# Differences of output weights computed beside the recurrent stage instead of beside attention

## The chip, the core and the metric

One NeuronCore of a Trainium2 chip runs the whole program. The metric is the device time of one execution in microseconds (us), lower is better. The engines are named as in the profile: PE (TensorE), ACT (ScalarE), DVE (VectorE), POOL (GpSimd) and SP (SyncE, which only issues transfers here). Each engine works through its own instructions in order and meets the others at semaphores: a waiting instruction holds back all that stands behind it on its engine.

## The reference

A hybrid decoder layer on 1024 tokens of width 2048, all in float32:

```python
h = _rmsnorm(x, norm_g[l])
proj = jnp.einsum('bsd,de->bse', h, w_in[l])
xa, ga, q, ckv, gb, qi, ki, wi = jnp.split(proj, IN_SPLITS, axis=-1)
ya = _rglru_branch(xa, ...) * jax.nn.silu(ga)      # 8 blocks of 128 channels, a linear recurrence over tokens
yb = _dsa_branch(q, ckv, qi, ki, wi, ...) * jax.nn.silu(gb)   # 8 heads, each query keeps 256 keys
y = jnp.concatenate([ya, yb], axis=-1)
x = x + jnp.einsum('bse,ed->bsd', y, w_out[l])
return _rmsnorm(x, final_norm_g)
```

The last product, y (1024 x 2048) times w_out (2048 x 2048), is the one that the change prepares for.

## The kernel before

Float32 products are built from a high and a low part of each operand: three matmuls (low*high, high*low, high*high) stand for one. The work has five stages: norm and transposition of x, the index scores, the recurrent stage (8 blocks g), the projections and top-k rounds for attention (8 heads), attention itself (8 heads), and the output product.

**The weight pipeline.** Until attention the weights of w_in come in tiles of 2048 x 128, in four pieces j of 128 x 512 each. A piece goes through one set of buffers: SP loads w_raw[j] (`weights`, L599, waits until the last tile's piece j is cut, w_lo_s), POOL multiplies it by the norm's gain (L910), ACT rounds it to the high part (`high`, L1006, L1011; waits for PE to be done with the last tile's piece), POOL subtracts to get the low part (`low`, L906, L912), and PE multiplies. A tile is 96 matmuls of 128 x 512 for PE.

**The recurrent stage.** The loop over g has two tiles a turn: A (the branch's input) and B (its gate). PE does tile A, tile B, then 12 matmuls for the gates. ACT's order in a turn is (`lru`, L1110): pieces 0 and 1 of tile B, y_hi of the block before (L1108), pieces 2 and 3 of B, xc from tile A's result, the four pieces of the next tile A (L1124), and then, when PE has the gates, a chain of sigmoids, tanh, exp, square and root with three table loads (L1127 to L1138). DVE has the taps of the convolution, two rounds of top-k for the attention stage, and the end of the recurrence, whose last product (L1880) is the block's y. POOL's order is the four pieces of A, the four of B, then y_lo of the block before (`low_y`, L915, L918). SP's order is

```python
            with sp.Fori(1, G) as g:
                lru_loads(g)          # eight pieces, tiles A and B
                gate_loads(g)
                y_stores(g - 1)       # waits for y_hi_s, then for y_lo_s
```

so the loads of the next turn's tile A stand behind the wait for y_lo (L670). The next block's sigmoids overwrite the buffers of y and wait for these stores.

**The output product** is done by Winograd's variant of Strassen's scheme, with seven products in place of eight of quarter matrices. Four of its weight matrices are chained differences of the quarters of w_out: b12-b11, b22-b12, b22-(b12-b11), and that minus b21 turned round. They are written to DRAM (t_d) and read back by the output stage. Before the change they are made during attention: unit u of 16 covers 128 rows and 512 of 1024 columns. SP loads four pieces of 128 x 512 (`t_load`, L761, L764), POOL makes four differences, each waiting for the one before (`differences`, L937 to L947), SP waits for them, stores four pieces (`t_store`, L767, L770), waits until the stores have landed (L771) and loads the next unit but one. Two sets of buffers (tw, L583) lie in space that attention leaves free.

**SP's queue in attention** (`head_loads`, L778) is one list by head: key weights, two t_store calls, the first half of the next head's queries (`q_loads`, L734, L736, wait for lg_mm), the bias (L741), values, y (L745), one t_store, the second half of the queries. PE's logits (L1547) wait for these queries. POOL's queue has the gates' loads (`gate_loads`, L956, L961) between the differences.

After the last recurrent block, two tiles of the projection for attention (T_ATT, T_ATT + 1) run through the same pipeline with the last y_lo behind them; then PE transposes wuk (L1501), whose load SP issued before (L692).

Of the kernel before, what the change touches and what calls it, by code (L numbers as in the profile page):

```python
# [30 lines left out]
P = 128  # L31
# [64 lines left out]
UNITS_T = 2 * KH  # L96
# [63 lines left out]
def layer(nc, a, out):  # L160
# [18 lines left out]
    with ctx:  # L179
# [130 lines left out]
        mask_at = 4 * (3 * PIECES * PK * P + SCORED + 6 * S + 2 * P)  # L310
        pu = ExitStack()
# [271 lines left out]
        tw = [[t[:, KT - 2 + s, k * OC:(k + 1) * OC] for t in (plain_hi, plain_lo) for k in range(2)] for s in range(2)]  # L583
# [5 lines left out]
        def w_rows(c0, n):  # L589

            v = w_in.rearrange("(j k p) e -> j p k e", j=PIECES, p=P)
            return [v[j, :, :, ds(c0, n)] for j in range(PIECES)]
# [5 lines left out]
        def _(sp):  # L598
            def weights(t, c0, n=P):  # L599

                for j, src in enumerate(w_rows(c0, n)):
                    sp.wait_ge(w_lo_s, 4 * t + j + 1)
                    sp.dma_start(w_raw[:, j, :, 0:n], src).then_inc(w_in_s[j], 16)
# [49 lines left out]
            def lru_loads(g):  # L653
                weights(T_LRU + 2 * g, COL_XA + g * P)
                weights(T_LRU + 1 + 2 * g, COL_GA + g * P)
# [17 lines left out]
            with sp.Fori(1, G) as g:  # L673
                lru_loads(g)
                gate_loads(g)
                y_stores(g - 1)
# [14 lines left out]
            att_loads(0)  # L691
            sp.dma_start(wuk[:, :, :], a["w_uk"][0].rearrange("h d c -> d h c")).then_inc(wuk_in, 16)  # L692
            y_stores(G - 1)

            att_loads(1)
# [65 lines left out]
            def t_load(u):  # L761
                m, p = u // 2, u % 2
                for n, (k0, e0) in enumerate(((0, 0), (0, NHALF), (KH, 0), (KH, NHALF))):
                    sp.dma_start(tw[u % 2][n], w_out[(k0 + m) * P:(k0 + m + 1) * P, e0 + p * OC:e0 + (p + 1) * OC]  # L764
                                 ).then_inc(t_in[u % 2], 16)

            def t_store(u):  # L767
                sp.wait_ge(t_sub, 4 * u + 4)
                for n, i in enumerate((0, 3, 1, 2)):
                    sp.dma_start(t_d[n, u % 2, u // 2], tw[u % 2][i]).then_inc(t_st, 16)  # L770
                sp.wait_ge(t_st, 64 * u + 64)  # L771
                if u + 2 < UNITS_T:
                    t_load(u + 2)

            t_load(0)
            t_load(1)

            def head_loads(h):  # L778

                sp.wait_ge(k_mm_s, 2 * h + 2)  # L780
                wk_loads(h + 1)
                for u in (3 * h - 2, 3 * h - 1):
                    if 0 < u < UNITS_T:
                        t_store(u)
                sp.wait_ge(lg_mm, 8 * h + 4)
                q_loads(h + 1, 0)
                if h > 0:
                    sp.wait_ge(lg_used, 8 * h)
                tb_load(h + 1)
                if h % 2 == 0 and h < NH - 2:  # L790
                    sp.wait_ge(v_mm_s, 2 * h + 4)
                    wv_loads(h // 2 + 1)
                if h < G - CT:
                    y_loads(h, y_ld)
                if 3 * h < UNITS_T:
                    t_store(3 * h)
                sp.wait_ge(lg_mm, 8 * h + 8)
                q_loads(h + 1, 1)
# [70 lines left out]
        def _(pool):  # L869
# [36 lines left out]
            def low(t):  # L906
                for j in range(PIECES):
                    part = w_raw[:, j, :, :]
                    pool.wait_ge(w_in_s[j], 16 * t + 16)
                    nc.gpsimd.tensor_tensor(part, part, gain(j, P), ALU.mult).then_inc(w_g_s, 1)  # L910
                    pool.wait_ge(w_hi_s, 4 * t + j + 1)
                    nc.gpsimd.tensor_tensor(w_lo[:, j, :, :], part, w_hi[:, j, :, :].bitcast(F32), ALU.subtract  # L912
                                            ).then_inc(w_lo_s, 1)

# [7 lines left out]
            with pool.Fori(1, G) as g:  # L922
                low(g * 2 + T_LRU)
                low(g * 2 + (T_LRU + 1))
                low_y(g - 1)
            low(T_ATT)
            low(T_ATT + 1)
# [8 lines left out]

            def differences(u):  # L937

                b11, b12, b21, b22 = tw[u % 2]
                pool.wait_ge(t_in[u % 2], 64 * (u // 2) + 64)  # L940
                nc.gpsimd.tensor_tensor(b11, b12, b11, ALU.subtract).then_inc(t_sub, 1)
                pool.wait_ge(t_sub, 4 * u + 1)
                nc.gpsimd.tensor_tensor(b12, b22, b12, ALU.subtract).then_inc(t_sub, 1)
                pool.wait_ge(t_sub, 4 * u + 2)
                nc.gpsimd.tensor_tensor(b22, b22, b11, ALU.subtract).then_inc(t_sub, 1)
                pool.wait_ge(t_sub, 4 * u + 3)
                nc.gpsimd.tensor_tensor(b21, b22, b21, ALU.subtract).then_inc(t_sub, 1)  # L947
# [8 lines left out]
            def gate_loads(h, last=False):  # L956
                for r in range(4):
# [5 lines left out]
                    if r > 0 and 3 * h + r - 1 < UNITS_T:  # L963
                        differences(3 * h + r - 1)
# [710 lines left out]
        def _(dve):  # L1675
# [291 lines left out]
            def cut_y(h, r):  # L1967

                tok = slice(2 * r * P, 2 * (r + 1) * P)
                if h == NH - 2 and r == 0:  # L1970
                    dve.wait_ge(t_st, 64 * UNITS_T)
# [231 lines left out]
```

## Time and profile before

| What | Value |
|---|---|
| median of 3 runs | 1529.29 us (1528.16 to 1529.73) |
| the profiled execution, device time | 1528.59 us |
| its span, first to last instruction | 1526.5 us |
| mean granted TensorE clock | 0.986 of full speed |
| PE busy | 1451.6 us, 95% of the span |
| DVE, ACT, POOL busy | 1077.2, 635.9, 738.1 us |

The span is the stretch between the first and the last instruction; the device time has 2.1 us around it. The page cuts the span into 40 slices of 38.2 us, with a digit of busy tenths each:

```profile
PE   8999999999999999999999999887777999999996
...
POOL 4354555344565555454444443444443155556580
PEclk9999999999999999999999999999899999999998
DMA  8222111112222212345422223677777463344366
```

The recurrent stage is slices 8 to 16 (about 301 to 655 us), attention slices 25 to 31 (about 965 to 1225 us). A "busy" PE row says that a matmul was in flight.

### The profile page before, as it was taken

The page shows a single profiled execution, that of the slowest core. Times are in us where ns is not written, and L with a number is a line of the kernel's source. Part 1 is how long each engine was busy: PE and PEld are TensorE (multiplying, and loading weights), DVE is VectorE, ACT ScalarE, POOL GpSimd, SP SyncE. Part 2 cuts the span into 40 slices and gives each one's busy share as a digit, 9 for nine tenths or more (in the row PEclk, how much of TensorE's full clock was granted, in tenths as well). Part 3 has the DMA queues.
Part 4 walks back from the last instruction along what each step waited for, and adds up shares of the span by engine and source line. Part 5 has one row for each costly group of instructions (what it writes and reads, how often), then busy time and mean ns, then how long its engine had stood idle before and what let it go on. Part 6 is the DMA issues. An engine that isn't in the chain of part 4 may idle for free.

```text
span 1526.5 us, 21103 instructions
## 1 busy us (share of the span) xinstructions
PE 1451.6 (95%) x7320; PEld 1287.7 (84%) x7320; DVE 1077.2 (71%) x1704; ACT 635.9 (42%) x917; POOL 738.1 (48%) x573
## 2 busy tenths in 40 slices
PE   8999999999999999999999999887777999999996
PEld 7899999888888888888888888776666888888885
DVE  6477666588777788876555556586566883799956
ACT  7345555444434444422111111443333543453563
POOL 4354555344565555454444443444443155556580
PEclk9999999999999999999999999999899999999998
DMA  8222111112222212345422223677777463344366
GB/s 282 76 56 76 49 41 48 30 48 87 86 76 73 78 45 86 96 147 164 136 77 94 92 89 111 209 248 258 247 257 251 138 204 103 101 156 158 103 226 264
DMA packets 163014, 197.14 MB, mean 129 GB/s; under 512 B 12566, under 2 KB 109960, under 8 KB 161928
## 3 DMA queue, kind: packets, MB, share of 16 engines
q1 hardware_dynamic: 161416, 192.15, 39.1%
q0 software_dynamic: 1536, 4.20, 0.8%
q8 instruction: 35, 0.57, 0.2%
q14 instruction: 27, 0.22, 0.0%
HBM read 141.26 MB, written 55.05 MB: 129 GB/s over the span
## 4 chain that ended last, share of the span: by engine, by line
PE 78%; DMA 9%; SPq 5%; DVE 4%; issue 1%; ACT 1%; POOL 1%; DVEq 0%; ACTq 0%
PE ps L1335 17%; PE ps L1336 17%; PE ps L1337 17%; DMA t_dram<-plain_lo 7%; PE ps L1584 5%; PE ps L1586 5%; PE ps L1585 5%; PE ps L1455 2%; PE ps L1457 2%; SPq L770 2%; SPq L764 2%; DMA wo_raw<-in_w_out 1%; PE ps L1574 1%; PE ps L1347 1%; DVE rt L2108 1%
## 5 line engine op out<-in xcount | busy, mean ns | idle before, releaser
L1335 PE MATMUL ps<-hT_hi,w_lo 128*128 128x512 f32 (+1 forms) x1344 | 496.4, 369 | 0.0
L1337 PE MATMUL ps<-hT_hi,w_hi 128*128 128x512 f32 (+1 forms) x1344 | 495.8, 369 | 0.0
L1336 PE MATMUL ps<-hT_lo,w_hi 128*128 128x512 f32 (+1 forms) x1344 | 495.8, 369 | 0.0
L912 POOL TENSOR_TENSOR w_lo<-w_raw,w_hi 128x512 fp32r<-128x512 f32 x168 | 235.5, 1402 | 429.6 <-ACT w_hi L1011 429.6
L1335 PEld LDWEIGHTS ps<-hT_hi,w_lo 128*128 128x128 f32 x1344 | 254.1, 189 | 29.8
L1336 PEld LDWEIGHTS ps<-hT_lo,w_hi 128*128 128x128 f32 x1344 | 254.1, 189 | 29.6
L1337 PEld LDWEIGHTS ps<-hT_hi,w_hi 128*128 128x128 f32 x1344 | 254.0, 189 | 29.2
L1011 ACT ACTIVATE w_hi<-w_raw 128x512 fp32r<-128x512 f32 x168 | 105.6, 629 | 405.2 <-PE ps L1337 251.2
L910 POOL TENSOR_TENSOR w_raw<-w_raw,g_col 128x512 f32<-128x512 f32 x168 | 210.3, 1252 | 36.2 <-DMA w_raw<-in_w_in 36.2
L953 POOL TENSOR_TENSOR wo_lo<-wo_raw,wo_hi 128x512 fp32r<-128x512 f32 x104 | 151.6, 1460 | 112.9 <-ACT wo_hi L1215 112.8
L1848 DVE MATCH_REPLACE8 scores<-top,scores 128x384 f32<-128x384 f32 (+2 forms) x192 | 165.8, 876 | 0.0
L1584 PE MATMUL ps<-wo_hi,hT_lo 128*128 128x512 f32 x416 | 158.1, 380 | 0.4 <-POOL wo_lo L953 0.3
L1585 PE MATMUL ps<-wo_lo,hT_hi 128*128 128x512 f32 x416 | 157.7, 379 | 0.0
L1586 PE MATMUL ps<-wo_hi,hT_hi 128*128 128x512 f32 x416 | 157.7, 379 | 0.0
L1843 DVE MAX8 top<-scores 128x8 f32<-128x384 f32 (+2 forms) x192 | 155.2, 877 | 0.7
L1818 DVE SCALAR_TENSOR_TENSOR scores<-relu,w_nat,scores 128x384 f32<-128x384 f32 (+2 forms) x96 | 104.5, 1096 | 63.0 <-ACT relu L1086 63.0
L1215 ACT ACTIVATE wo_hi<-wo_raw 128x512 fp32r<-128x512 f32 x104 | 90.8, 876 | 113.6 <-PE ps L1586 107.9
L1086 ACT ACTIVATE relu<-ps 128x384 f32<-128x384 f32 (+2 forms) x96 | 72.8, 758 | 65.2 <-PE ps L1457 63.6
L1886 DVE TENSOR_TENSOR ig<-ps,ig 128x1024 f32<-128x1024 f32 x8 | 9.8, 1224 | 116.5 <-ACT ig L1165 116.5
L1584 PEld LDWEIGHTS ps<-wo_hi,hT_lo 128*128 128x128 f32 x416 | 78.6, 189 | 12.5 <-issue 1.5
L1586 PEld LDWEIGHTS ps<-wo_hi,hT_hi 128*128 128x128 f32 x416 | 78.6, 189 | 11.1
L1585 PEld LDWEIGHTS ps<-wo_lo,hT_hi 128*128 128x128 f32 x416 | 78.6, 189 | 11.0
(244 smaller groups left out, 2168.1 us busy)
## 6 DMA issues: line engine op xcount, KB each, us to landing
w_raw<-in_w_in SPq DMA_DIRECT2D x168, 256.0 KB, 2.8
wo_raw<-t_dram SPq DMA_DIRECT2D x64, 256.0 KB, 2.6
wo_raw<-in_w_out SPq DMA_DIRECT2D x48, 256.0 KB, 3.3
xin<-in_x SPq DMA_DIRECT2D x8, 1024.0 KB, 6.8
plain_hi<-in_w_out SPq DMA_DIRECT2D x32, 256.0 KB, 3.4
plain_lo<-in_w_out SPq DMA_DIRECT2D x32, 256.0 KB, 5.1
t_dram<-plain_hi SPq DMA_DIRECT2D x32, 256.0 KB, 6.1
t_dram<-plain_lo SPq DMA_DIRECT2D x32, 256.0 KB, 6.6
```

The lines of the kernel that those rows point to most:

```text
L910: nc.gpsimd.tensor_tensor(part, part, gain(j, P), ALU.mult).then_inc(w_g_s, 1)
L912: nc.gpsimd.tensor_tensor(w_lo[:, j, :, :], part, w_hi[:, j, :, :].bitcast(F32), ALU.subtract).then_inc(w_lo_s, 1)
L953: nc.gpsimd.tensor_tensor(halves(lo), parted_out(wo_raw[r % 4][:, :]), halves(hi).bitcast(F32), ALU.subtract).then_inc(wo_lo_s, 1)
L1011: nc.scalar.activation(w_hi[:, j, :, :], w_raw[:, j, :, :], ACT.Copy).then_inc(w_hi_s, 1)
L1335: nc.tensor.matmul(o, wlo, hi, start=(kt == 0), stop=False)
L1336: nc.tensor.matmul(o, whi, lo, start=False, stop=False)
L1337: return nc.tensor.matmul(o, whi, hi, start=False, stop=(kt == KT - 1))
L1584: nc.tensor.matmul(o, hT_lo[:, s0 + m, tok], whi, start=(m == 0), stop=False)
L1585: nc.tensor.matmul(o, hT_hi[:, s0 + m, tok], wlo, start=False, stop=False)
L1586: return nc.tensor.matmul(o, hT_hi[:, s0 + m, tok], whi, start=False, stop=(m == KH - 1))
L1843: found = step.did(nc.vector.max(top8[:, q, :], scores[:, off(q):off(q) + (q + 1) * P]))
L1848: marked = step.did(nc.vector.match_replace(left, top8[:, q, :], left, TAKEN))
```

## The change

The differences move from attention to the recurrent stage. The eight buffers are now 128 x 256 (TC = 256 columns) in space that only attention's mask uses later, in two sets s; a unit is 128 rows m and 256 columns (p, s), 32 units in all, four in each turn g of the loop (m = g - 1), the last four beside the tiles T_ATT and T_ATT + 1. POOL makes two differences ahead of each of pieces 1, 2 and 3 of a tile, and two behind piece 3. SP's list has the four loads, four stores and the wait for their landing of each unit between the weight pieces; `y_stores` stays last in the turn, and the gates' loads come before the last unit's load. The load of wuk, whose buffer lies over the new ones, moves behind the last store and y_stores(G - 1). In attention, t_load, t_store, the differences on POOL and DVE's wait for t_st are gone.

```diff
-UNITS_T = 2 * KH
+TC = OC // 2
...
+        tw = [[alloc(pu)(f"tw{s}{i}", [P, TC])[:, :] for i in range(4)] for s in range(2)]
...
-            def weights(t, c0, n=P):
-                for j, src in enumerate(w_rows(c0, n)):
+            def weights(t, c0, n=P, js=range(PIECES)):
+                for j in js:
+                    src = w_rows(c0, n)[j]
...
-            with sp.Fori(1, G) as g:
-                lru_loads(g)
-                gate_loads(g)
-                y_stores(g - 1)
+            w_k = w_out.rearrange("(k p) e -> k p e", p=P)
+            def t_load(m, p, s):
+                for n, (k0, e0) in enumerate(((0, 0), (0, NHALF), (KH, 0), (KH, NHALF))):
+                    at = e0 + p * OC + s * TC
+                    sp.dma_start(tw[s][n], w_k[ds(m + k0, 1), :, at:at + TC].rearrange("o p e -> (o p) e")
+                                 ).then_inc(t_in[s], 16)
+            def t_store(m, p, s):
+                sp.wait_ge(t_sub, m * 16 + (8 * p + 4 * s + 4))
+                for n, i in enumerate((0, 3, 1, 2)):
+                    sp.dma_start(t_d[n, p, ds(m, 1), :, s * TC:(s + 1) * TC].rearrange("o p e -> (o p) e"), tw[s][i]
+                                 ).then_inc(t_st, 16)
+            def t_stored(m, p, s):
+                sp.wait_ge(t_st, m * 256 + (128 * p + 64 * s + 64))
+            def w_pair(g, t, c_a, c_b, first=False, last=False):
+                weights(t, c_a, js=range(2))
+                if not first:
+                    t_store(g - 2, 1, 0)
+                weights(t, c_a, js=[2])
+                if not first:
+                    t_stored(g - 2, 1, 0)
+                t_load(g - 1, 0, 0)
+                weights(t, c_a, js=[3])
+                if not first:
+                    t_store(g - 2, 1, 1)
+                weights(t + 1, c_b, js=[0])
+                if not first:
+                    t_stored(g - 2, 1, 1)
+                t_load(g - 1, 0, 1)
+                weights(t + 1, c_b, js=[1])
+                t_store(g - 1, 0, 0)
+                weights(t + 1, c_b, js=[2])
+                t_stored(g - 1, 0, 0)
+                t_load(g - 1, 1, 0)
+                weights(t + 1, c_b, js=[3])
+                t_store(g - 1, 0, 1)
+                if not last:
+                    gate_loads(g)
+                t_stored(g - 1, 0, 1)
+                t_load(g - 1, 1, 1)
+                if not last:
+                    y_stores(g - 1)
+            w_pair(1, T_LRU + 2, COL_XA + P, COL_GA + P, first=True)
+            with sp.Fori(2, G) as g:
+                w_pair(g, g * 2 + T_LRU, g * P + COL_XA, g * P + COL_GA)
...
-            att_loads(0)
+            w_pair(G, T_ATT, COL_Q, COL_GB, last=True)
+            weights(T_ATT + 2, COL_Q + P, js=range(2))
+            t_store(G - 1, 1, 0)
+            weights(T_ATT + 2, COL_Q + P, js=range(2, PIECES))
+            t_store(G - 1, 1, 1)
+            y_stores(G - 1)
+            t_stored(G - 1, 1, 1)
             sp.dma_start(wuk[:, :, :], a["w_uk"][0].rearrange("h d c -> d h c")).then_inc(wuk_in, 16)
-            y_stores(G - 1)
-            att_loads(1)
+            weights(T_ATT + 3, COL_GB + P)
...
-                for u in (3 * h - 2, 3 * h - 1):
-                    if 0 < u < UNITS_T:
-                        t_store(u)
...
-                if 3 * h < UNITS_T:
-                    t_store(3 * h)
...
+            def difference(m, p, s, k):
+                b11, b12, b21, b22 = tw[s]
+                before = m * 16 + (8 * p + 4 * s + k)
+                if k == 0:
+                    pool.wait_ge(t_in[s], m * 128 + (64 * p + 64))
+                else:
+                    pool.wait_ge(t_sub, before)
+                to, x0, x1 = ((b11, b12, b11), (b12, b22, b12), (b22, b22, b11), (b21, b22, b21))[k]
+                nc.gpsimd.tensor_tensor(to, x0, x1, ALU.subtract).then_inc(t_sub, 1)
-            def low(t):
+            def low(t, m=None, p=0):
                 for j in range(PIECES):
+                    if j > 0 and m is not None:
+                        for k in range(2):
+                            difference(m, p, (j - 1) // 2, (j - 1) % 2 * 2 + k)
                     part = w_raw[:, j, :, :]
...
+                if m is not None:
+                    for k in range(2, 4):
+                        difference(m, p, 1, k)
...
-                low(g * 2 + T_LRU)
-                low(g * 2 + (T_LRU + 1))
+                low(g * 2 + T_LRU, g - 1, 0)
+                low(g * 2 + (T_LRU + 1), g - 1, 1)
                 low_y(g - 1)
-            low(T_ATT)
-            low(T_ATT + 1)
+            low(T_ATT, G - 1, 0)
+            low(T_ATT + 1, G - 1, 1)
...
-                    if r > 0 and 3 * h + r - 1 < UNITS_T:
-                        differences(3 * h + r - 1)
...
-                if h == NH - 2 and r == 0:
-                    dve.wait_ge(t_st, 64 * UNITS_T)
```

## Rows read from the trace of the kernel before

**Rows 1.** The page, the chain that ended last: shares of the span by line

```profile
PE ps L1335 17%; PE ps L1336 17%; PE ps L1337 17%; DMA t_dram<-plain_lo 7%; PE ps L1584 5%; PE ps L1586 5%; PE ps L1585 5%; PE ps L1455 2%; PE ps L1457 2%; SPq L770 2%; SPq L764 2%; DMA wo_raw<-in_w_out 1%; PE ps L1574 1%; PE ps L1347 1%; D
```

**Rows 2.** Waits of the queue on SP, 960 to 1185: us in total, times, longest

```profile
SPq L764 <- DMA t_dram<-plain_lo: 89.9, 14, 8.1
```

**Rows 3.** Waits of PE, 960 to 1226: us in total, times, longest

```profile
PE ps L1547 <- DMA q_lo<-q_lo_dram: 35.3, 8, 7.9
PE ps L1512 <- DVE yf L1965: 9.5, 5, 2.6
PE ps L1555 <- DVE prob_sb L1958: 7.4, 8, 2.7
```

**Rows 4.** Stretches: us; busy PE, PEld, DVE, ACT, POOL; PEclk; DMA share; GB/s

```profile
449.00:492.00 43.00, 43.00 (x201) 37.66 (x200) 35.12 (x53) 19.57 (x22) 23.69 (x17) 1.00 0.24 75
...
983.00:1175.00 192.00, 146.22 (x821) 128.60 (x820) 128.29 (x342) 75.93 (x155) 90.36 (x82) 0.91 0.77 254
1175.00:1225.00 50.00, 45.17 (x270) 39.57 (x269) 38.09 (x115) 26.39 (x51) 8.55 (x11) 1.00 0.51 170
...
1070.00:1080.00 10.00, 3.45 (x14) 3.45 (x15) 2.20 (x10) 0.92 (x3) 4.54 (x4) 0.55 0.87 270
```

**Rows 5.** Timeline of SP's queue in the second head: start, us, what

```profile
1032.49 0.43 SPq L736 DMA_DIRECT2D q_lo<-q_lo_dram  x1
```

**Rows 6.** Timeline of POOL, one turn of the recurrent loop: start, us, what [idle before]

```profile
443.44 1.84 POOL L910 TENSOR_TENSOR w_raw<-w_raw,g_col 128x512 f32<-128x512 f32 x1 [3.89 <-DMA w_raw<-in_w_in]
...
449.21 1.28 POOL L912 TENSOR_TENSOR w_lo<-w_raw,w_hi 128x512 fp32r<-128x512 f32 x1 [0.82 <-ACT w_hi L1011]
...
455.41 1.28 POOL L912 TENSOR_TENSOR w_lo<-w_raw,w_hi 128x512 fp32r<-128x512 f32 x1 [0.82 <-ACT w_hi L1011]
...
467.62 1.28 POOL L912 TENSOR_TENSOR w_lo<-w_raw,w_hi 128x512 fp32r<-128x512 f32 x1 [9.94 <-ACT w_hi L1011]
468.86 2.02 POOL L910 TENSOR_TENSOR w_raw<-w_raw,g_col 128x512 f32<-128x512 f32 x1
...
481.23 2.38 POOL L918 TENSOR_TENSOR y_lo<-sg,y_hi 128x1024 fp32r<-128x1024 f32 x1
```

**Rows 7.** Timeline of SP's queue, the same turn

```profile
439.58 0.35 SPq L671 DMA_DIRECT2D y_lo_dram<-y_lo  x1
440.49 16.74 SPq L603 DMA_DIRECT2D w_raw<-in_w_in  x8
...
483.63 0.36 SPq L671 DMA_DIRECT2D y_lo_dram<-y_lo  x1
```

**Rows 8.** Timeline of ACT, the same turn

```profile
455.74 1.28 ACT L1127 ACT_TABLE_LOAD   x1 [0.41 <-PE ps L1485]
...
466.93 0.61 ACT L1011 ACTIVATE w_hi<-w_raw 128x512 fp32r<-128x512 f32 x1
...
475.22 1.06 ACT L1108 ACTIVATE y_hi<-sg 128x1024 fp32r<-128x1024 f32 x1 [3.60 <-DVE sg L1880]
```

**Rows 9.** Timeline of POOL, two differences of the first unit

```profile
976.59 1.27 POOL L943 TENSOR_TENSOR plain_hi<-plain_lo,plain_hi 128x512 f32<-128x512 f32 x1
977.94 1.27 POOL L945 TENSOR_TENSOR plain_lo<-plain_lo,plain_hi 128x512 f32<-128x512 f32 x1
```

**Rows 10.** The page, DMA issues: count, KB each, median us from issue to landing

```profile
t_dram<-plain_lo SPq DMA_DIRECT2D x32, 256.0 KB, 6.6
...
y_hi_dram<-y_hi SPq DMA_DIRECT2D x8, 512.0 KB, 2.6
...
wuk<-in_w_uk SPq DMA_DIRECT2D x1, 1024.0 KB, 5.4
```

**Rows 11.** Timeline of POOL, the first and the last of the eight y_lo

```profile
347.68 2.38 POOL L918 TENSOR_TENSOR y_lo<-sg,y_hi 128x1024 fp32r<-128x1024 f32 x1
...
657.18 2.38 POOL L918 TENSOR_TENSOR y_lo<-sg,y_hi 128x1024 fp32r<-128x1024 f32 x1
```

**Rows 12.** Instructions that read wuk: ns min/median/max, first and last start

```profile
L1501 PE MATMUL ps<-ident,wuk x16: 272/272/273, 672.9 to 674.6; 128*128 128x128 f32 x16
```

More of the change, by code:

```diff
@@ L310, in layer @@
         mask_at = 4 * (3 * PIECES * PK * P + SCORED + 6 * S + 2 * P)
+        pu = ExitStack()
+        tw = [[alloc(pu)(f"tw{s}{i}", [P, TC])[:, :] for i in range(4)] for s in range(2)]
+        pu.close()
         pu = ExitStack()
@@ L582, in layer @@
         x12 = [plain_lo[:, KH + 2 * q:KH + 2 * q + 2, NT:S] for q in range(NQ)]
-        tw = [[t[:, KT - 2 + s, k * OC:(k + 1) * OC] for t in (plain_hi, plain_lo) for k in range(2)] for s in range(2)]
         c11_back = [plain_hi[:, KH + 2 * q:KH + 2 * q + 2, NT:S] for q in range(NQ)]
@@ L759, in _ @@
             sp.wait_ge(w_used, 4 * (TILES - 1) + G // PK + 4)
[L761 to L776, printed above, removed]
             def head_loads(h):
@@ L935, in _ @@
             pool.wait_ge(gate_st, 16 * (NH + 1))
[L937 to L947, printed above, removed]
             def low_out(c, m):
```

## The prediction

> **What bounds the kernel now.** I read the chain that ended last first. Three quarters of it is PE's matmuls, but 7% is one kind of transfer, the stores of differences, with 2% each for SP issuing them and their loads [rows 1]. So in attention time hangs on SP's list. Next, SP's waits there: before reloading, SP stands 89.9 us for stores to land [rows 2], and the second half of the next queries stands behind (its issue in the second head: [rows 5]). Then PE's waits: 35.3 us in 8 waits for those queries, 9.5 for gated outputs and 7.4 for probabilities [rows 3]. Last, the stretches [rows 4]: in 983 to 1175 PE is busy 146.2 of 192 us at a mean granted clock of 0.91, with the DMA engines at 0.77; in 1175 to 1225, with the differences done, it is busy 45.2 of 50 at 1.00. One recurrent turn instead has PE busy all of its 43 us. There a matmul was always in flight, which says nothing yet of how near the others are.
>
> To see that, I followed one turn on the other queues. It is a ring. POOL ends y_lo (481.23 + 2.38 = 483.6; a turn earlier 439.6) [rows 6]; only then does SP issue its store and, behind it, the next tile A's pieces (439.58, 440.49) [rows 7]; POOL waits 3.89 us for the first and cuts four, 3.1 us each by the two w_lo at 449.21 and 455.41 [rows 6]; ACT rounds the fourth and then runs its sigmoid chain from 455.74, at whose end it rounds tile B's first piece at 466.93 [rows 8]; POOL cuts it at 467.62, then three more, then makes the next y_lo at 481.23 [rows 6]. The period is 483.63 - 439.58 = 44.05 us [rows 7]. In all of it the only wait for PE is 0.41 us, ahead of the sigmoids [rows 8]. So the ring needs 43.6 us by itself, beside PE's 44.05. **POOL looks half idle here (23.7 us of 43 [rows 4]), yet what it does stands in a ring with 0.4 us to spare.** Of its idle time only the 9.94 us ahead of 467.62, while ACT runs its chain, are free [rows 6].
>
> **The cost in the recurrent stage.** A difference of 128 x 256: 512 columns take 1.28 us and 1024 take 2.38 [rows 6], so 512 more cost 1.10; 256 columns are then 1.28 - 0.55 = 0.73. Each waits for the one before; two starts 1.35 apart at 1.27 of work [rows 9] give 0.08 for that. A pair is 1.6 us. I bound the pair between 1.3 (half of 1.28 each, no handover) and 3.0 (both at the rate of the gain multiplication at 468.86, 2.02 us where DVE's end of the recurrence runs beside it [rows 6]). I take 1.6, since all but one pair lie outside that stretch.
>
> Tile A: three pairs stand ahead of its fourth piece, 4.8 us; the fourth pair, behind it, falls into the free 9.94 us and costs nothing. The first pair also waits for its load. With y_lo's end as zero: two weight issues until 1.8; four stores at some 0.47 each (an issue is 0.43 [rows 5]) until 3.7; their landing 2.6 after the last issue as y's stores do in this stage [rows 10], 5.9; four loads until 7.8, the last, issued at 7.3, landed by 10.1, with 2.8 taken for it (a weight piece issued at 440.49 [rows 7] is used at 443.44 [rows 6]). POOL is done with piece 0 at 7.8, so it waits 2.3 us. Bounds for that: 0 if the transfers are quicker by 1 each, 10 if each takes the 6.6 that the stores took among attention's transfers [rows 10]; the value near the recurrent stage's own row is taken. Together 7.1 us, less PE's 0.41: 6.7.
>
> Where only a page has the price: the Trainium skill, "DMA: Bandwidth & Descriptors", section "Anatomy of one DMA — SWDGE (gpsimd) path", gives a transfer as 2.0 us plus bytes over 436 GB/s. It is fitted on another queue; by it 128 KB land in 2.3 us (an estimate), the wait would be 1.5 us and the sum below 6 us smaller.
>
> Tile B: all four pairs stand between its first piece and y_lo, because y_lo is last: 6.4 us. One of them meets the slow stretch and costs 1.4 more, but pushes a slow multiplication (2.02 against about 1.0) out of it, so I leave 6.4. y_hi is no new limit: ACT gets y at 475.22 [rows 8], 6.7 later in the new order is 481.9, before POOL asks for B's third piece.
>
> A turn: 44.05 + 6.7 + 6.4 = 57.15 us, **13.1 more**. PE's own 44 us are no longer the bound. There are eight y_lo, first at 347.68 and last at 657.18 [rows 11], so seven full turns: 91.7 us. The turn ahead of the first y_lo has no store to wait for and ACT waits for PE there anyway; it pays tile B's 6.4 and part of tile A's, 8 us (bounds 6.4 and 13). Given back at the end: PE read wuk at 672.9 [rows 12], 13.3 us behind the last y_lo (657.18 + 2.38 = 659.6). Now wuk's load is issued some 2.9 us after y_lo and lands 5.4 later [rows 10], so PE can go on 8.3 behind it: 5.0 back. Sum: 91.7 + 8 - 5.0 = **94.7 us lost**. The 128 issues of each kind that SP now makes (0.47 each) sit in its waits for w_lo; the loads of gates, now later, have about 10 us. Bounds, from a turn longer by 10 (pairs of 1.3, no wait for loads) to one longer by 16.5 (some pairs slowed, loads at 5): 72 and 119.
>
> **The gain in attention.** 35.3 us of waits for queries go, since SP then issues both halves as soon as their buffer is free, most of a head early. The low clock goes too: 146.2 x 0.09 = 13 us at most, and part of it lay beside waits; I take 8. What is late next: DVE, busy 128.3 of the 192, and its probabilities and gated outputs (16.9 us of PE's waits now [rows 3]), which I expect to grow by about 3. Gain 40 us; bounds 28 and 52, the latter if nothing takes the waits' place. As a check, the last stretch's 90% busy would make the 146 - 8 us into 153 in place of 192, a gain of 39. The transfers themselves, DVE's removed wait and POOL's free queue in attention are worth nothing more; PE had no wait on them.
>
> **Sum.** +94.7 - 40 = +55. The profiled execution took 1528.6 us, 0.7 less than the median of 1529.3; it becomes 1583.6, and I give 1584.
>
> **Rivals.**
> *The ring opens and the differences are hidden.* If POOL's idle time could take them, as its 23.7 of 43 us suggest [rows 4], the stage would keep 44.05 a turn and only attention's gain would be left: 1529 - 40 = 1489, faster. It decides at one place: whether anything but y_lo's end sets when SP issues tile A's first piece. Against it: 0.02 us between the two (483.61 [rows 6], 483.63 [rows 7]). Chance 0.09.
> *Half hidden.* The ring is lengthened by some 6 us a turn, if ACT's chain or the slow stretch gives time back that I count as fixed: +48 - 40, 1537. Chance 0.06.
> *Worse by transfers, or no gain in attention.* Stores and loads that land as in attention (6.6 us) make the first wait 10 us, not 2.3: a turn is 7.7 longer, 54 in all, 1638; or DVE takes up the place of the queries and only 20 are gained, 1604; half of each, 1618. For it: nothing in the recurrent stage, where DMA share is 0.24 [rows 4]. Chance 0.10.
> *The clock.* With about 13 us of idle PE in a turn its granted clock may fall to 1.2 GHz for stretches; 1070 to 1080 shows 0.55 after a wait for queries of this size [rows 4]. If it fell for good, PE's 44 us would be 88 and the stage 44 x 7 = 308 us longer, some 1797 in all. If it falls for 10 us a turn, PE's tiles end 5 us later, which the ring doesn't feel. Chance of the first 0.03.
> A rule of the skill beside these: "GPSIMD Engine Reference", "Specifications", says that GpSimd's way to SBUF contends with VectorE instructions that have two SBUF inputs. The row at 468.86 agrees (2.02 us); by the rule alone the pairs beside DVE's single-input max and replace keep 1.6.
>
> **How the numbers follow.** My forecast, 1556 to 1611 with its bounds (72 - 44 = +28, and 119 - 36 = +83, opposite ends of both terms taken as unlikely together), has 0.72. The range 1545 to 1618 adds the inner part of the worse case and little of the half-hidden one; it leaves out the hidden case, the clock and the outer part of the worse, some 0.2. A measurement of this kernel can tell 0.2% (3 us) from no change. Faster: 0.09 and a little of the half-hidden, 0.10. Same 0.03. Slower 0.87.
>
> **What the new profile should show.** A period of 57 us between y_lo rows in place of 44; POOL waiting some 2 us for tw's load ahead of a turn's first difference; PE idle some 13 us a turn, named by waits for w_lo; differences of 0.73 us. In attention: no wait of PE for q_lo, SP idle on lg_mm, a clock near 1.00. I am wrong in the recurrent part if turns stay near 44, and in attention if its length falls by less than 28 us.

## The result and the profile after

| | before | after |
|---|---|---|
| median | 1529.37 us (1528.16 to 1529.73, 4 runs) | 1567.05 us (1566.64 to 1567.75, 4 runs) |
| ratio, after to before | | 1.0248 (95% interval 1.0231 to 1.0266) |
| profiled execution, span | 1528.6, 1526.5 us | 1567.2, 1565.4 us |
| first key matmul of attention starts | 964.8 us | 1067.8 us (103.0 later) |
| attention, from there to the start of its last read-out matmul | 260.2 us | 196.3 us (63.9 less) |

The change is slower by 37.7 us, inside the range and on the side that was forecast, 17 us less than forecast. The table gives the balance: 103.0 lost ahead of attention, 63.9 won in it. That leaves 39.1, where the two profiled executions differ by 38.6.

**The recurrent stage.** The first fence has the eight y_lo and the differences of the kernel after, in the view of one line or tile and in the groups by line; min/median/max are in ns, and the two times are the first and last start.

```profile
L966 POOL TENSOR_TENSOR y_lo<-sg,y_hi x8: 2370/2375/2386, 356.7 to 763.4; 128x1024 fp32r<-128x1024 f32 x8
...
L946 POOL TENSOR_TENSOR tw<-tw 128x256 f32<-128x256 f32 x128 | 116.2, 908 | 30.6 <-DMA tw<-in_w_out 25.6
```

A turn is (763.4 - 356.7) / 7 = 58.1 us, where [rows 11] give 44.2. The next fence is POOL's timeline in one turn of the kernel after: start, duration, the idle time ahead and its releaser in brackets.

```profile
472.99 2.38 POOL L966 TENSOR_TENSOR y_lo<-sg,y_hi 128x1024 fp32r<-128x1024 f32 x1
479.92 1.04 POOL L955 TENSOR_TENSOR w_raw<-w_raw,g_col 128x512 f32<-128x512 f32 x1 [4.56 <-DMA w_raw<-in_w_in]
481.79 1.26 POOL L957 TENSOR_TENSOR w_lo<-w_raw,w_hi 128x512 fp32r<-128x512 f32 x1 [0.82 <-ACT w_hi L1045]
486.23 1.54 POOL L946 TENSOR_TENSOR tw<-tw 128x256 f32<-128x256 f32 x2 [3.18 <-DMA tw<-in_w_out]
487.72 1.04 POOL L955 TENSOR_TENSOR w_raw<-w_raw,g_col 128x512 f32<-128x512 f32 x1
...
510.56 1.26 POOL L957 TENSOR_TENSOR w_lo<-w_raw,w_hi 128x512 fp32r<-128x512 f32 x1 [8.04 <-ACT w_hi L1045]
511.78 4.38 POOL L946 TENSOR_TENSOR tw<-tw 128x256 f32<-128x256 f32 x2
516.12 2.02 POOL L955 TENSOR_TENSOR w_raw<-w_raw,g_col 128x512 f32<-128x512 f32 x1
518.95 1.27 POOL L957 TENSOR_TENSOR w_lo<-w_raw,w_hi 128x512 fp32r<-128x512 f32 x1 [0.82 <-ACT w_hi L1045]
520.18 1.53 POOL L946 TENSOR_TENSOR tw<-tw 128x256 f32<-128x256 f32 x2
...
530.85 2.37 POOL L966 TENSOR_TENSOR y_lo<-sg,y_hi 128x1024 fp32r<-128x1024 f32 x1
```

This is the ring of [rows 6] with the differences in it. The head of the ring is still y_lo: SP issues its store 0.02 us behind y_lo's end, and behind that the weights, stores and loads, as the same turn's timeline of SP's queue shows. The last line is ACT's, its table load ahead of the sigmoids:

```profile
475.39 0.36 SPq L674 DMA_DIRECT2D y_lo_dram<-y_lo  x1
476.40 1.05 SPq L606 DMA_DIRECT2D w_raw<-in_w_in  x2
477.75 1.96 SPq L687 DMA_DIRECT2D t_dram<-tw  x4
479.96 0.41 SPq L606 DMA_DIRECT2D w_raw<-in_w_in  x1
482.18 1.91 SPq L681 DMA_DIRECT2D tw<-in_w_out  x4
...
498.69 1.28 ACT L1161 ACT_TABLE_LOAD   x1
```

Pairs cost 1.54 us, but the first one of tile B, beside the end of DVE's recurrence, costs 4.38. POOL stands 3.18 us for the operands that SP loads only at 482.18; over the seven turns this wait is 3.2 to 4.3 us, 3.7 in the mean (25.6 / 7). ACT's table load for the sigmoids, 16.1 us behind y_lo's end before [rows 6, 8], is now 23.3 behind (498.69); from the chain's end (w_lo at 510.56) to y_lo it is 20.3 us, where it was 13.6.

What PE pays for it, in the waits of PE and the stretches of the kernel after (busy time of PE, PEld, DVE, ACT and POOL with their counts, then granted clock, DMA share, GB/s):

```profile
PE ps L1369 <- POOL w_lo L957: 61.2, 27, 5.2
PE ps L1535 <- DMA wuk<-in_w_uk: 4.4, 1, 4.4
PE ps L1589 <- DVE prob_sb L1992: 2.9, 9, 1.0
...
476.00:534.00 58.00, 48.89 (x207) 40.63 (x206) 35.25 (x52) 20.19 (x23) 35.72 (x33) 0.94 0.42 129
766.00:780.00 14.00, 9.58 (x40) 8.32 (x39) 11.70 (x22) 6.04 (x8) 9.84 (x9) 0.76 0.72 224
...
1068.00:1264.00 196.00, 192.63 (x1194) 172.36 (x1193) 154.51 (x494) 113.89 (x230) 21.66 (x35) 1.00 0.43 141
```

In the recurrent turn (the row of 476 to 534) PE is idle 9 of 58 us, not the 13 that were forecast. It is busy for 48.9 us, at a clock of 0.94, where a turn took 44 before.

**Attention.** The last row above is all of attention: PE is busy 192.6 of 196 us at a clock of 1.00, and of the 52.2 us of waits in [rows 3] 2.9 are left. The same view of the kernel before, over its attention, shows both parts of the gain:

```profile
965.00:1225.00 260.00, 207.17 (x1196) 182.39 (x1195) 179.48 (x494) 113.84 (x230) 105.30 (x99) 0.93 0.71 236
```

Waits give back 52.2 - 2.9 = 49.3 us. The same matmuls take 207.2 - 192.6 = 14.5 us less at the higher clock; together 63.8. DVE too is busy 25 us less with the same 494 instructions. The groups of DVE show where (mean ns of one is the second number behind the bar); before, in 983 to 1160:

```profile
L1958 DVE TENSOR_SCALAR prob_sb<-prob_sb,sums 128x768 f32<-128x768 f32 (+7 forms) x40 | 27.4, 686 | 1.4
...
L1975 DVE TENSOR_TENSOR hT_lo<-yf,hT_hi 128x256 fp32r<-128x256 f32 x20 | 16.7, 834 | 0.7
L1974 DVE CAST hT_hi<-yf 128x256 fp32r<-128x256 f32 x20 | 11.6, 582 | 0.2
L1965 DVE TENSOR_TENSOR yf<-ps,gate 128x256 f32<-128x256 f32 x20 | 8.4, 419 | 3.4 <-DMA gate<-gate_dram 2.7 <-PE ps L1574 0.6
```

and after, in 1085 to 1262:

```profile
L1992 DVE TENSOR_SCALAR prob_sb<-prob_sb,sums 128x768 f32<-128x768 f32 (+7 forms) x59 | 32.7, 554 | 2.1
...
L2007 DVE TENSOR_TENSOR hT_lo<-yf,hT_hi 128x256 fp32r<-128x256 f32 x31 | 13.2, 425 | 1.1
L1999 DVE TENSOR_TENSOR yf<-ps,gate 128x256 f32<-128x256 f32 x31 | 13.0, 420 | 2.2 <-PE ps L1608 1.8
...
L2006 DVE CAST hT_hi<-yf 128x256 fp32r<-128x256 f32 x31 | 9.0, 290 | 0.2
```

The scaling of prob_sb, hT_lo and hT_hi read SBUF alone and were slower while POOL subtracted; yf, which reads one operand from PSUM (ps), was not (419 and 420 ns). The line of prob_sb mixes eight widths, in nearly equal numbers before and after; of one width, 896 columns, the mean fell from 1340 to 686 ns. Experiment 2 shows that it is POOL's work, and not the transfers beside it, that made them slow.

### The profile page after: what moved, and what is told of

Its sections match the earlier page's. It is cut to its first block, busy times and chain, and to the rows that moved or that the text cites. A ratio compares the mean times of both kernels' runs of the same rounds, so it can differ in the third digit from the quotient of the medians.

```text
span 1565.4 us, 21790 instructions
## 1 busy us (share of the span) xinstructions
PE 1472.5 (94%) x7320; PEld 1294.9 (83%) x7320; DVE 1045.1 (67%) x1704; ACT 635.3 (41%) x917; POOL 745.5 (48%) x637
## 4 chain that ended last, share of the span: by engine, by line
PE 44%; issue 25%; POOL 23%; DVE 3%; DMA 3%; ACT 2%; SPq 1%; POOLq 0%; ACTq 0%; DVEq 0%
POOL w_raw L955 8%; POOL tw L946 7%; PE ps L1369 6%; PE ps L1371 6%; PE ps L1370 6%; POOL w_lo L957 6%; PE ps L1618 5%; PE ps L1619 5%; PE ps L1620 5%; PE ps L1608 4%; PE ps L1589 2%; POOL y_lo L966 1%; DMA wo_raw<-in_w_out 1%; DVE rt L2140 1%; PE ps L1583 1%
## 5 line engine op out<-in xcount | busy, mean ns | idle before, releaser
L1369 PE MATMUL ps<-hT_hi,w_lo 128*128 128x512 f32 (+1 forms) x1344 | 509.2, 379 | 61.2 <-POOL w_lo L957 61.2
L1370 PE MATMUL ps<-hT_lo,w_hi 128*128 128x512 f32 (+1 forms) x1344 | 504.8, 376 | 0.0
L1371 PE MATMUL ps<-hT_hi,w_hi 128*128 128x512 f32 (+1 forms) x1344 | 504.3, 375 | 0.0
L957 POOL TENSOR_TENSOR w_lo<-w_raw,w_hi 128x512 fp32r<-128x512 f32 x168 | 225.9, 1345 | 407.3 <-ACT w_hi L1045 407.3
L1371 PEld LDWEIGHTS ps<-hT_hi,w_hi 128*128 128x128 f32 x1344 | 259.4, 193 | 31.7
L1370 PEld LDWEIGHTS ps<-hT_lo,w_hi 128*128 128x128 f32 x1344 | 259.8, 193 | 31.0
L955 POOL TENSOR_TENSOR w_raw<-w_raw,g_col 128x512 f32<-128x512 f32 x168 | 198.6, 1182 | 39.3 <-DMA w_raw<-in_w_in 39.3
L946 POOL TENSOR_TENSOR tw<-tw 128x256 f32<-128x256 f32 x128 | 116.2, 908 | 30.6 <-DMA tw<-in_w_out 25.6
L1120 ACT ACTIVATE relu<-ps 128x384 f32<-128x384 f32 (+2 forms) x96 | 72.9, 759 | 65.1 <-PE ps L1491 63.8
L997 POOL DMA_DIRECT2D gate<-gate_dram x32 | 17.8, 555 | 167.6 <-DVE yf L1999 159.1
L1892 DVE SCALAR_TENSOR_TENSOR xc<-ps,par_t,xc 128x1023 f32<-128x1023 f32 (+2 forms) x24 | 30.8, 1282 | 88.0 <-ACT xc L1151 85.7
```

Of the source, the lines that this page charges most:

```text
L946: nc.gpsimd.tensor_tensor(to, x0, x1, ALU.subtract).then_inc(t_sub, 1)
L1369: nc.tensor.matmul(o, wlo, hi, start=(kt == 0), stop=False)
L1370: nc.tensor.matmul(o, whi, lo, start=False, stop=False)
L1371: return nc.tensor.matmul(o, whi, hi, start=False, stop=(kt == KT - 1))
```

## The experiments

In most of them the time of interest is that of one part: *turn* is the mean distance between y_lo rows, *attention* runs from the first key matmul to the last read-out matmul, as in the table. (Some expectations have 260.7 and 196.2 us for the 260.2 and 196.3 of the table, with an end read a little differently.) Except for 9 and 11 each experiment is a single run; the runs of the kernel before that were made beside them took 1524.1 to 1531.5 us, so a difference of a few us in the time of a run says little.

**1. Without differences: what both kernels carry.**

```diff
-            t_load(0)
-            t_load(1)
...
-                        t_store(u)
...
-                        differences(3 * h + r - 1)
```

> The kernel before without any differences: the product reads quarters of w_out in place of the four difference matrices, and neither SP nor POOL has anything of them. It leaves that part of the computation out. If attention's gain of 64.5 us in the changed kernel (260.7 to 196.2 us from the first key matmul to its end) comes from the differences being gone from attention and from nothing else, attention is 196 us here, the recurrent turns stay at 44.05, and the run takes 1528.6 - 64.5 = 1464 us. If part of the gain came from something else in the changed kernel, it is above 1475.

1464.26 us, attention 196.4, as expected. PE's waits and the clock in it are those of the kernel after. The 196.4 us are the floor of attention, and all differences together cost the kernel before 65 us.

**2. The differences' transfers and SP's waits, but no subtractions on POOL** (on the kernel before; leaves the subtractions out).

```diff
-                sp.wait_ge(t_sub, 4 * u + 4)
+                sp.wait_ge(t_in[u % 2], 64 * (u // 2) + 64)
...
-                        differences(3 * h + r - 1)
```

> The kernel before with all of the differences' loads, stores and SP's waits for landing, but without POOL's subtractions (what is stored is what was loaded; that part is left out). Theory 1, everything hangs on SP's list: PE's waits for queries stay near 35 us, a little less because a round is 5.4 us shorter, attention 245 to 258 us. Theory 2, POOL's two-input work slows DVE: DVE's scaling of probabilities falls from 692 to about 543 ns a piece, its low part of y from 719 to 425, and attention shortens by 15 us or more with PE's waits for DVE gone, even where those for queries stay.

1523.94 us, attention 255.7: only 4.5 less, as theory 1 has it. Of theory 2 the durations hold, and the gain does not. DVE's instructions are fast again (its product with sums 523 ns in 983 to 1160), and PE waits as long, now for the queries nearly alone. Waits of PE in attention:

```profile
PE ps L1545 <- DMA q_lo<-q_lo_dram: 41.4, 10, 7.1
PE ps L1553 <- DVE prob_sb L1956: 1.4, 3, 1.0
```

**3. SP does not stand behind its own stores** (on the kernel before, nothing left out): the wait for landing and the next load move to the next call.

```diff
             def t_store(u):
+                if u > 0:
+                    sp.wait_ge(t_st, 64 * u)
+                    if u + 1 < UNITS_T:
+                        t_load(u + 1)
...
-                sp.wait_ge(t_st, 64 * u + 64)
-                if u + 2 < UNITS_T:
-                    t_load(u + 2)
```

> The kernel before with the same differences in attention, but SP issues the stores of a unit and goes on; the wait for their landing and the next load come at the next unit's call. Theory 1: queries are in time, PE's 35 us of waits for them go, the clock rises, attention 205 to 215 us and the run near 1480. Theory 2 (traffic: at a DMA share of 0.76 the transfers themselves are late): PE still waits 20 us or more for queries, attention 240 or more, the run above 1505.

1501.39 us, attention 232.0: 28 us won, not the 45 to 55 expected. No wait for queries is left. DVE takes its place:

```profile
PE ps L1556 <- DVE prob_sb L1959: 18.1, 12, 3.5
PE ps L1535 <- DVE yf L1966: 4.6, 4, 2.6
PE ps L1513 <- DVE yf L1966: 3.1, 2, 2.4
```

SP's wait for landings is down from 89.9 [rows 2] to 41.5 us, not to zero; two of the three calls of a head stand back to back in its list, so the wait of the second has nothing ahead of it to hide behind.

**4. Experiments 2 and 3 together** (leaves the subtractions out). The transfers stay, and SP stands 51.6 us for landings.

> The kernel before with SP's standing wait taken out as in the run without the standing wait, and GpSimd's subtractions of the differences left out as well; the transfers of w_out and of the differences' operands stay. It leaves the differences out. If the standing queue and GpSimd's work are the two causes of the slow attention, this cell of the two by two comes to 196 to 205 us of attention and a run of 1464 to 1473. If the traffic itself costs time, the attention stays at 215 us or more and the run at 1483 or more.

1491.87 us, attention 224.4. The first theory, two causes that add, fell: 28.0 us over the floor were still there, as PE's waits for q_lo (17.7 us) and a clock of 0.93 in 983 to 1160. Either the transfers themselves were the cost, or SP's remaining standing.

**5. All of that traffic, SP never standing.** Loads go to buffers that no store reads; stores read two pieces that are loaded once (7 of 8 transfers of a unit stay). The lines of code are against experiment 4.

```diff
+                if u > 1:
+                    sp.wait_ge(t_in[u % 2], 48 * (u // 2))
...
-                if u > 0:
-                    sp.wait_ge(t_st, 64 * u)
-                    if u + 1 < UNITS_T:
-                        t_load(u + 1)
...
+                if u > 0 and u + 1 < UNITS_T:
+                    t_load(u + 1)
...
-                    sp.dma_start(t_d[n, u % 2, u // 2], tw[u % 2][i]).then_inc(t_st, 16)
+                    sp.dma_start(t_d[n, u % 2, u // 2], tw[n % 2][3]).then_inc(t_st, 16)
```

> The run with only the transfers left, changed so that SP never has a reason to stand for a store: each unit loads three pieces of w_out, not four, into buffers that no store reads, and its four stores read two pieces that are loaded once. It leaves the differences out, and moves 7 of the 8 transfers of a unit. Two theories of the 28.0 us by which the attention of the run with only transfers (224.4 us) is longer than that without any differences (196.4). If it is the transfers' load on the DMA engines, 7/8 of it stays: attention about 221 us, run about 1488. If it is SP's remaining standing of 51.6 us ahead of the next queries, it goes: attention 196 to 201 us, run 1464 to 1469.

1465.53 us, attention 196.3: the floor. In 983 to 1160, the stretch of this kernel

```profile
983.00:1160.00 177.00, 174.06 (x1074) 155.51 (x1073) 143.43 (x457) 101.95 (x206) 19.18 (x32) 1.00 0.83 298
```

and of the one without differences

```profile
983.00:1160.00 177.00, 174.06 (x1072) 155.42 (x1071) 141.57 (x451) 100.91 (x204) 20.41 (x33) 1.00 0.42 142
```

are the same to PE, at a DMA share of 0.83 against 0.42. So 7/8 of the transfers cost PE nothing here, and the 28 us of experiment 4 were SP's standing.

**6. The same with POOL's four subtractions of a unit put back**, on the three pieces it loads (against experiment 5; leaves the differences out).

```diff
-                    sp.wait_ge(t_in[u % 2], 48 * (u // 2))
+                    sp.wait_ge(t_sub, 4 * u - 4)
...
+                a1, a2, a3 = tw[u % 2][:3]
+                pool.wait_ge(t_in[u % 2], 48 * (u // 2) + 48)
+                nc.gpsimd.tensor_tensor(a1, a2, a1, ALU.subtract).then_inc(t_sub, 1)
...
+                        differences(3 * h + r - 1)
```

> The run in which SP never stands for a store (attention 196.3 us, run 1465.5) with GpSimd's four subtractions of a unit put back, on the three pieces that each unit loads; SP reloads them when the subtractions of a unit before are done. It leaves the differences out as that one does. It holds GpSimd's work and the transfers beside attention with SP seldom standing. If GpSimd's work slows VectorE enough to put it on the path, as the 25.8 us of PE's waits for VectorE in the run without the standing wait suggest, attention is 215 to 222 us and the run 1484 to 1491. If those waits came from SP's lateness and the slower VectorE has room, attention is 196 to 202 us and the run 1465 to 1471.

1506.31 us, attention 238.8: 42.5 over experiment 5, more than the upper end of either forecast. Waits of PE, and the stretch 983 to 1160:

```profile
PE ps L1560 <- DVE prob_sb L1963: 17.8, 12, 4.9
PE ps L1539 <- DVE yf L1970: 7.9, 3, 3.7
PE ps L1517 <- DVE yf L1970: 7.3, 3, 2.4
...
983.00:1160.00 177.00, 147.06 (x839) 129.35 (x838) 135.91 (x352) 76.94 (x157) 90.79 (x84) 0.92 0.77 267
```

SP stood 7.5 us in all for these buffers. PE has 33.0 us of waits for DVE, whose product with sums took 805 ns in this stretch (553 in experiment 5). POOL in turn stood 44.3 us for its operands with its loads of gates behind, and DVE 10.4 for gates. So POOL's work reaches PE in two ways, by slower instructions of DVE and by gates that come late behind the differences in POOL's list. Of PE's 33.0 us of waits 17.8 are for probabilities and 15.2 for gated outputs, which need the gates too. How much of the 42.5 goes to each way was not separated.

| attention, us | POOL idle | POOL subtracts |
|---|---|---|
| SP stands 86 to 90 us | 255.7 (2) | 260.2 (before) |
| SP stands 42 to 52 us | 224.4 (4) | 232.0 (3) |
| SP stands 0 or 8 us | 196.3 (5) | 238.8 (6) |

The numbers in brackets are the experiments. The two causes overlap: 59.4 us over the floor for SP's standing alone, 42.5 for POOL's work alone, 63.9 for both. Row 3's right cell differs from row 2's by other order too, so the two aren't compared with each other.

**7. The kernel after without POOL's pairs** (its transfers stay; leaves the differences out): `t_store` waits for t_in in place of t_sub, and the calls of `difference` go.

> The changed kernel with all loads, stores and waits of the differences on SP in their new places, but without POOL's subtractions (that part is left out). If the turn is lengthened by POOL's pairs in a ring and by its wait for their load, the turn is back at 44.05 us and the run at about 1567 - 7 x 14 - 5 = 1464. If it is SP's longer list (32 more issues and four waits for landing a turn) that holds the weights back, the turn stays above 50 and the run above 1505.

1463.17 us, turn 44.2. The 128 more loads and stores in SP's list, with waits for landing, cost nothing where POOL doesn't wait for them.

**8. y_lo's store behind the next tile A's loads** (the kernel after, nothing left out), which opens the ring at SP:

```diff
+                    y_lo_store(g - 2)
...
-                    y_stores(g - 1)
+                    y_hi_store(g - 1)
```

> The changed kernel with one thing moved in SP's list: the wait for y_lo and its store stand behind the next turn's tile A and behind the stores of the last unit, not ahead of them. Ring theory: POOL's waits for the first weight piece (4.2 to 4.6 us) and for the first load of differences (3.2 to 4.2) go, the pairs stay; a turn is 58.1 - 7.8 = 50.3 us and the run about 1567 - 55 = 1512. If another wait holds the turn (ACT's chain, or PE at its lower clock), it stays at 58.

1519.52 us, turn 51.4, PE's waits for w_lo 28.7 us in place of 61.2. The ring at SP was worth 6.7 us a turn. 51.4 is 1.1 over what was expected. POOL's list is still longer by the pairs.

**9. The differences in POOL's gaps** (nothing left out): the eight differences of two units behind tile A's last piece, beside ACT's chain, and the eight of two more behind y_lo, ahead of the next tile A. SP's stores and loads move with them (not in the lines shown); the next tile A's weights are loaded behind y_lo's store as before.

```diff
-                    if j > 0 and m is not None:
-                        for k in range(2):
-                            difference(m, p, (j - 1) // 2, (j - 1) % 2 * 2 + k)
...
+                low(g * 2 + T_LRU)
+                unit(g - 1, 0)
+                low(g * 2 + (T_LRU + 1))
...
+                unit(g - 1, 1)
```

> The changed kernel with the same differences and buffers, placed where POOL is idle: two units (four pairs) behind tile A's last piece, while ACT runs its chain, and two behind y_lo, while tile A's pieces are loaded; SP's stores and loads follow that. Weights still wait for y_lo. Ring theory: of the second group's 6.2 us some 4 are hidden by the load, the first is hidden whole, so a turn is 45.9 us, 1.9 more than before, and the run about 1529 - 64 + 7 x 1.9 + 4 (wuk's load, now behind the last unit) = 1482. If POOL's sum of work is what counts and not its place, the turn stays near 58 and the run at 1567.

1485.28 us (1485.00 to 1485.81, 4 runs), ratio to before 0.9728 (0.9709 to 0.9747); turn 46.7, against 45.9 expected. POOL's timeline of it:

```profile
440.65 2.38 POOL L961 TENSOR_TENSOR y_lo<-sg,y_hi 128x1024 fp32r<-128x1024 f32 x1
442.99 7.89 POOL L942 TENSOR_TENSOR tw<-tw 128x256 f32<-128x256 f32 x8
450.83 1.04 POOL L953 TENSOR_TENSOR w_raw<-w_raw,g_col 128x512 f32<-128x512 f32 x1
...
463.24 6.31 POOL L942 TENSOR_TENSOR tw<-tw 128x256 f32<-128x256 f32 x8
469.50 1.04 POOL L953 TENSOR_TENSOR w_raw<-w_raw,g_col 128x512 f32<-128x512 f32 x1
473.82 1.27 POOL L955 TENSOR_TENSOR w_lo<-w_raw,w_hi 128x512 fp32r<-128x512 f32 x1 [3.28 <-ACT w_hi L1044]
```

The eight in the gap of ACT's chain leave 3.28 us of it; the eight behind y_lo, where POOL used to wait 3.89 us for weights [rows 6], take 7.89. The expectation had 6.2 for these, which is most of its miss.

**10. The same with tile A's loads ahead of y_lo's store.**

> The last kernel and, besides, tile A's loads ahead of the wait for y_lo. Ring theory: the load is hidden behind the two units already, so this changes nothing by itself: a turn of 45.9 us, the run within 4 us of the last kernel's. If the load's latency still stood in the ring the turn would fall by up to 4 us, to 44.05.

1485.96 us, turn 46.7: nothing changes against experiment 9, as expected, though both turns are 0.8 over the 45.9. POOL has no wait for a transfer left in either; its only waits are for ACT, so what bounds the turn is POOL's list with ACT's chain, not SP's.

**11. Experiment 9 with one set of four buffers of 512 columns** (nothing left out).

```diff
-        tw = [[alloc(pu)(f"tw{s}{i}", [P, TC])[:, :] for i in range(4)] for s in range(2)]
+        tw = [alloc(pu)(f"tw{i}", [P, OC])[:, :] for i in range(4)]
...
-                for s in range(2):
-                    for k in range(4):
-                        difference(m, p, s, k)
+                for k in range(4):
+                    difference(m, p, k)
```

> The kernel with its pairs moved into the gaps, with one set of four buffers of 512 columns in place of two sets of 256: half as many differences, each twice as long, one behind tile A's last piece and one behind y_lo. If each instruction carries a fixed cost, four long ones take 5.4 us where eight short ones took 6.3, the turn is 45.8 us in place of 46.7 and the run 1478. If the time goes with the columns alone, or the single set makes POOL wait for its operands, the run is 1485 or above.

1477.96 us (1476.14 to 1479.24, 4 runs), **ratio to before 0.9672 (0.9652 to 0.9692)**, the fastest of the kernels that leave nothing out; turn (667.4 - 349.7) / 7 = 45.4. The same work in fewer, longer instructions:

```profile
461.79 5.38 POOL L936 TENSOR_TENSOR tw<-tw 128x512 f32<-128x512 f32 x4
...
485.96 2.37 POOL L954 TENSOR_TENSOR y_lo<-sg,y_hi 128x1024 fp32r<-128x1024 f32 x1
488.30 6.52 POOL L936 TENSOR_TENSOR tw<-tw 128x512 f32<-128x512 f32 x4
```

It is 13.7 us from the 1464.3 without any differences. PE's wait for wuk, whose load stands behind the last stores, is 8.1 of it, and the clock behind this wait (0.74 in 684.4 to 692) some 2. The turns are 1.2 longer each, but PE comes to that wait only 3.3 us later than it does without differences (676.3 against 673.0).

## Why the prediction was right in sign and 17 us off

*The ring.* Right. The rival "the ring opens" was put at one place, whether anything but y_lo's end sets when SP issues tile A's first piece: SP's store of y_lo, which the pieces follow, is still 0.02 us behind y_lo's end, and experiments 7 and 8 show that the loss is POOL's pairs in a ring that closes at SP. That POOL looked half idle gave no room.

*Tile A*, predicted 7.1 us, against 23.3 - (16.1 - 0.41) = 7.6. The pairs cost 1.5 each, not 1.6. The wait for operands was 3.2 us in this turn, not 2.3, because the four loads began 6.8 us behind y_lo's end and not 5.9. In the mean of the seven turns it was 3.7, and the loads began 6.8 behind. The step's way of adding up SP's list was right.

What the step weighed from the Trainium skill, "DMA: Bandwidth & Descriptors", "Anatomy of one DMA — SWDGE (gpsimd) path": by its formula 128 KB land in an estimated 2.3 us. The medians of this trace, on SP's queue, are 2.4 us for the loads and 2.2 for the stores, so its number holds here, and yet the wait came out longer, not shorter: the lateness of the issue decided it.

*Tile B*, predicted 6.4, measured 20.3 - 13.6 = 6.7. The slow pair was taken to cost 1.4 more and to push a slow multiplication out; it cost 2.8 more (4.38), and the multiplication behind it was slow all the same (2.02). What it did push out are the next two slow rows of POOL before:

```profile
471.70 2.41 POOL L912 TENSOR_TENSOR w_lo<-w_raw,w_hi 128x512 fp32r<-128x512 f32 x1 [0.82 <-ACT w_hi L1011]
474.07 2.02 POOL L910 TENSOR_TENSOR w_raw<-w_raw,g_col 128x512 f32<-128x512 f32 x1
```

They took 1.27 and 1.04 us after, 2.1 less together. So the term came out near by two misses that cancel.

*The sum ahead of attention*, predicted 94.7, measured 103.0:

| term | predicted | measured |
|---|---|---|
| seven turns | 91.7 | 7 x (58.1 - 44.2) = 97.2 |
| the first | 8 | 356.7 - 347.7 = 9.0 |
| back at wuk | -5.0 | (773.2 - 672.9) - (763.4 - 657.2) = -5.9 |
| from wuk to attention | not there | 103.0 - 100.3 = 2.7 |

The last is the clock: from 773.2 to attention PE doesn't wait, and its granted clock is 0.58 in 773 to 780, behind the 4.4 us of waiting for wuk, where the same stretch before is at 1.00.

*The clock in the turns* did not fall for good (a rival at 0.03): it was 0.94 with 9 us of idle PE in a turn. As forecast the ring did not feel that, since ACT's sigmoids did not wait for PE.

*A sum among the rivals.* Half of the worse transfers and half of the missing gain is 1584 + 27 + 10 = 1621, not 1618.

*Attention: the step that failed.* Predicted gain 40, bounds 28 and 52; measured 63.9. It failed in "what is late next: DVE … which I expect to grow by about 3". The waits for DVE went from 16.9 to 2.9, a difference of 17 from the forecast. The reasoning took DVE's 128 busy us of 192 as its own need, when part of that was POOL's doing: the same instructions are up to twice as long beside POOL's subtractions. That row was in the argument, but only for POOL's side ([rows 6], 2.02) and only in the recurrent stage. Another part were the gates, whose loads stand behind the differences in POOL's list: DVE stood 7.9 us for them in attention before, and PE 9.5 for gated outputs; no wait of PE for these is left after. That "POOL's free queue in attention" is worth nothing more is the same error; experiment 6 gives POOL's work 42.5 us when SP seldom stands. The clock term was 14.5 and not 8, since with all waits gone the whole 0.07 came back. The transfers were put at nothing, and experiment 5 bears that out.

*The range.* Attention's gain lay 12 us outside its own bounds, and the loss ahead of it was 8.3 above its term. The two misses have opposite signs in the sum: 23.9 - 8.3 = 15.6 of the 17 us. With the loss as forecast the run would have been 1529.3 + 94.7 - 63.9 = 1560, still in the range. So the sign and the range rest on the recurrent part, which was right, and part of the nearness is luck.

The sentence on the Trainium skill, "GPSIMD Engine Reference", "Specifications", stood beside the recurrent stage alone, and there it held: the pairs beside DVE's max and replace took 1.54 us. Its rule names DVE instructions with two SBUF inputs or in a mode with two ports; the trace agrees, with 834 and 425 ns for the first kind and 419 and 420 ns for a product with a PSUM operand. The cast of one input (582 and 290 ns) falls under it only if it runs in such a mode, which no run here shows. Carried over to attention it would have spoken for a larger gain.

## What to carry to other kernels

An engine that is half idle has room only where its idle time isn't inside a chain that closes on itself: follow one turn through the queues, and put new work in a gap that another engine's chain leaves (with the same differences, experiments 9 and 11 made of a 2.5% loss a gain of 2.7 and 3.3%). When work leaves a stage, ask also what it did to the durations of its neighbours, since a busy share that is read beside it isn't theirs alone. Two causes of which each is enough hide each other: taking POOL's work away gave 4.5 us of attention, taking away all but 7.5 us of SP's standing 21 (experiment 6 against before), and both together 64. So a cause is priced by what it costs alone above a floor.

## What the runs showed of the hardware

- Differences of 128 x 256 took 0.77 us each, and 2.19 (4.38 / 2) beside the end of DVE's recurrence; at 128 x 512 about 1.35 each, so by an estimate a fixed part of some 0.2 us goes with each instruction of the chain (2 x 0.77 - 1.35).
- DMA engines at 0.83 busy and 298 GB/s did not delay PE by anything that its row shows, though the loads of q_lo took 7.4 us in the median, against 3.4 without the differences. When SP issued them did: with SP standing 51.6 us, PE waited 17.7 us for q_lo (experiment 4).
- DVE's subtraction of two SBUF operands, 128 x 256, took 425 ns without POOL's subtractions (the kernel after, experiment 2) and 834 in the kernel before; its product with a PSUM operand took 420 and 419.
- PE's granted clock was 0.94 in turns with 9 us of idle PE, 0.92 in experiment 6 with 30 of 177 us idle, and 1.00 where PE was idle 3 of 177.
